# The third up projection with one matmul for high and low inputs

## The edit

The third up projection takes the wide form: per tile one 512-column matmul of the high weights with the high and low inputs and one 256-column matmul of the low weights with the high inputs; per unit ScalarE copies one sum out of the bank (`copy_high`) and VectorE adds the other (`scaled_sum`). From the second quad of this stage POOL makes the low weights of slots 0, 1 and 2, and VectorE those of slot 3; before, POOL made slots 0 and 2.

```diff
-POOL_SLOTS |= {name: ((), (0, 2)) for name in ("up0", "up1", "up2")}
+POOL_SLOTS |= {"up0": ((), (0, 2)), "up1": ((), (0, 2)), "up2": ((), (0, 1, 2))}
 
-WIDE = ("up0", "up1")
+WIDE = ("up0", "up1", "up2")
```

## The computation

```python
xn = rmsnorm_2(h, g_ffn[i])
u = causal_depthwise_conv(xn @ w_up[i], conv_w[i], conv_b[i])   # 1024 -> 2 * 2816
gate, val = jnp.split(u, 2, axis=-1)
h = h + (jax.nn.gelu(gate) * val) @ w_down[i]
```

## Baseline

| | before |
|---|---|
| median of 3 runs | 933.09 us (932.97 to 933.99) |
| profiled execution | 936.74 us, its span 935.0 us |
| TensorE matmul busy (PE) | 916.9 us (98%), 6898 matmuls |
| VectorE busy (DVE) | 667.6 us (71%) |
| ScalarE busy (ACT) | 552.3 us (59%) |
| GpSimd busy (POOL) | 173.5 us (19%) |
| granted TensorE clock, mean over the span | 0.995 of full speed |

### Profiler output for the unedited kernel

One profiled execution on the slowest core, in us unless ns is written; L12 is line 12 of the kernel. 1 busy time (PEld: TensorE's weight loads), 2 busy tenths in 40 slices (PEclk: granted clock), 3 DMA queues, 4 the chain that ended last, 5 costly groups with the idle time before them and its releaser, 6 DMA issues.

```text
span 935.0 us, 19813 instructions
## 1 busy us (share of the span) xinstructions
PE 916.9 (98%) x6898; PEld 865.6 (93%) x6898; DVE 667.6 (71%) x1296; ACT 552.3 (59%) x938; POOL 173.5 (19%) x94
## 2 busy tenths in 40 slices
PE   8999999999999999999999999999999999999996
PEld 7999888889998999988888999989999999999996
DVE  6886887786547665788778755787468877785566
ACT  7356776664435556576676545466557666664453
POOL 2320544420000002044443000000203444410000
PEclk9999999999999999999999999999999999999998
DMA  7557765567533544466556653444335655566521
GB/s 276 173 178 218 241 203 184 190 213 263 168 135 106 165 137 136 138 223 204 193 186 213 218 177 135 137 158 136 117 104 186 198 184 180 189 216 205 176 92 46
DMA packets 46329, 163.51 MB, mean 175 GB/s; under 512 B 5010, under 2 KB 9618, under 8 KB 46277
## 3 DMA queue, kind: packets, MB, share of 16 engines
q1 hardware_dynamic: 41704, 158.19, 51.4%
q10 hardware_dynamic: 4573, 4.62, 1.8%
HBM read 161.71 MB, written 3.44 MB: 177 GB/s over the span
## 4 chain that ended last, share of the span: by engine, by line
PE 84%; DVE 6%; issue 5%; ACT 2%; DMA 1%; POOL 1%; SPq 0%; DVEq 0%; ACTq 0%; POOLq 0%
PE psum L1349 17%; PE psum L1370 17%; PE psum L1371 16%; PE psum L1372 16%; PE psum L1350 8%; DVE wl L872 2%; PE psum L1481 1%; PE psum L1483 1%; PE psum L1484 1%; PE psum L1591 1%; DMA raw<-in_even_in 1%; PE psum L1566 1%; ACT wh L534 1%; PE psum L1554 1%; ACT work L712 0%
## 5 line engine op out<-in xcount | busy, mean ns | idle before, releaser
L534 ACT ACTIVATE wh<-raw 128x1024 fp32r<-128x1024 f32 (+2 forms) x270 | 301.1, 1118 | 166.3 <-PE psum L1372 155.0
L872 DVE TENSOR_TENSOR wl<-raw,wh 128x1024 fp32r<-128x1024 f32 (+2 forms) x204 | 272.3, 1339 | 83.7 <-ACT wh L534 83.2
L475 POOL TENSOR_TENSOR wl<-raw,wh 128x1024 fp32r<-128x1024 f32 x66 | 160.0, 2425 | 620.6 <-ACT wh L534 620.6
L1349 PE MATMUL psum<-xs,wh 128*128 128x512 f32 x704 | 247.1, 397 | 0.3 <-POOL wl L475 0.3
L1370 PE MATMUL psum<-xs,wh 128*128 128x256 f32 x800 | 229.7, 287 | 4.3 <-DVE wl L872 2.6
L1371 PE MATMUL psum<-xs,wh 128*128 128x256 f32 x800 | 226.2, 283 | 0.0
L1372 PE MATMUL psum<-xs,wl 128*128 128x256 f32 x800 | 226.2, 283 | 0.0
L1350 PE MATMUL psum<-xs,wl 128*128 128x256 f32 x704 | 196.4, 279 | 0.0
L1370 PE MATMUL psum<-ys,wh 128*128 128x256 f32 x672 | 190.9, 284 | 0.1
L1371 PE MATMUL psum<-ys,wh 128*128 128x256 f32 x672 | 190.1, 283 | 0.0
L1372 PE MATMUL psum<-ys,wl 128*128 128x256 f32 x672 | 190.1, 283 | 0.0
(11 more groups left out here) (212 smaller groups left out, 1008.7 us busy)
## 6 DMA issues: line engine op xcount, KB each, us to landing
raw<-in_up SPq DMA_DIRECT2D x132, 512.0 KB, 3.3
raw<-in_down SPq DMA_DIRECT2D x48, 704.0 KB, 4.3
raw<-in_qkv SPq DMA_DIRECT2D x48, 512.0 KB, 3.3
raw<-in_even_in SPq DMA_DIRECT2D x16, 512.0 KB, 4.0
raw<-in_out SPq DMA_DIRECT2D x16, 512.0 KB, 3.4
raw<-in_ple SPq DMA_DIRECT2D x8, 640.0 KB, 3.9
raw<-in_even_out SPq DMA_DIRECT2D x8, 512.0 KB, 3.3
toeplitz_dram<-table_dram ACTq DMA_DIRECT2D x1, 2048.0 KB
```

What stands on the lines that cost most here:

```text
L475: nc.gpsimd.tensor_tensor(low, raw[:, s, 0:tiles * P], high.bitcast(f32), ALU.subtract)\
L534: nc.scalar.activation(split_weights(q, s, tiles * P)[0], raw[:, s, 0:tiles * P], ACT.Copy).then_inc(hi_ready, 1)
L872: nc.vector.tensor_tensor(low, raw[:, s, 0:tiles * P], high.bitcast(f32), ALU.subtract).then_inc(lo_ready[s], 1)
L1349: nc.tensor.matmul(bank, wh[:, s, w], inputs(t), start=first, stop=False)
```

## Measured

Slower: a run takes 1.0% more time than it did.

The kernel with the change takes 943.49 us (942.48 to 945.38, 4 runs) beside 933.35 us before (932.97 to 933.99, 4 runs). The ratio is 1.0101 with a 95% interval of [1.0081, 1.0121]: 10.1 us slower, where 928.4 us and faster was forecast.

The account below looks back on a forecast made before the run. The prediction took TensorE to bound the third up projection, with VectorE, ScalarE and POOL staying under it. A saving of 4.7 us, expected nearly whole, gave 933.1 - 4.7 = 928.4 us, range 927.2 to 931.0 us.

Parts of the forecast that it names:

- That TensorE bounded the stage before, and that the wide form saves 4.7 us there: Third up projection: TensorE, busy all 98.00 us, needs 0.013 us less per tile over 352 tiles, about 126.4 to 121.7 us.
- The prices of the added and moved steps: Third up projection: ScalarE copy 0.383 us, VectorE add 0.428 us per unit; ten low parts, VectorE 1.22 us, POOL 2.41 us.
- That TensorE keeps the pace because VectorE with 106 us and ScalarE with 103 us of work stay under its 121.7 us: Third up projection: busy sums rise from about 99.6 (VectorE) and 85.6 us (ScalarE), yet stay under TensorE's time.
- That four banks and four weight slots let VectorE fall behind: Third up projection: these buffers let VectorE fall some units behind before TensorE waits; no time given.
- strongest rival: Third up projection: VectorE's 106 us busy, 13 and some 10 us waits make 129 us; kernel about 936 us; slower: 0.08.

## Looking back

### Why the prediction was wrong

**The main cause.** The wide form made TensorE faster, as forecast, and made the stage slower, because its extra VectorE add lengthened a cycle of hand-overs between VectorE and ScalarE beyond TensorE's own time. The convolution of each unit goes to and fro: VectorE scales the unit's sum, ScalarE makes the last tap from that, VectorE adds the two other taps, and only then comes to the next pair. In the third layer both units of a pair go through it, the gate half and the value half. The add stands before each scaling, so its 0.55 to 0.57 us (start to start) is in the cycle four times per quad of four units. With the change a quad took 12.13 us where TensorE needs 11.06 us. With the add alone left out the kernel took 930.04 us beside 934.32 us for the kernel before; with it, 943.49 us beside 933.35 us. With every step of the change kept and only the value half's taps moved one pair later on both engines, TensorE was back at 11.06 us per quad and the stage at 122.2 us instead of 130.2 us; the kernel took 933.8 us beside 934.01 us, since behind the stage a wait of TensorE of 3.0 us and, in the profiled execution, a lower clock after it (about 1.7 us, an estimate from its mean of 0.72 over 6 us) took the gain back.

**That TensorE bounded the stage before, and that the wide form saves 4.7 us there: right.** With copy and add left out the stage took 122.2 us, 4.6 us less than 126.8 us, and the kernel 928.74 us.

**The prices of the added and moved steps: right.** The copy took 0.368 us (forecast 0.383), the add 0.427 us (0.428), a low part (the subtraction that makes a unit's low weights) 1.216 us on VectorE and 2.404 us on POOL (1.22 and 2.41).

**That TensorE keeps the pace because VectorE with 106 us and ScalarE with 103 us of work stay under its 121.7 us: this is the step that failed.** The sums were not too low. At the changed kernel's rates (74.92 and 68.37 of 98 us) VectorE was busy about 99.5 us and ScalarE 90.8 us of the stage's 130.2 us. But a sum of busy times sets the pace only if the engine need never stand still, and here ScalarE's last tap waited for VectorE's scaling in every unit, and VectorE's taps for ScalarE's in three of four. With VectorE relieved of all its low parts in the stage, busy 50.64 instead of 56.71 of 75 us, a quad still took 12.09 us. In the order that repaired the stage VectorE was busy 63.73 of 75 us and TensorE lost nothing there.

**That four banks and four weight slots let VectorE fall behind: right for a while, and beside the point.** Until 732 us TensorE ran on without idle time. A buffer pays for a delay that ends, and this one came back in every quad.

**What was expected of the other side.** The forecast named this mechanism as its strongest rival, 129 us for the stage, and gave slower a chance of 0.08. The stage took 130.2 us. So its size for the stage was about right; what was wrong is that it was held unlikely, because the sums of busy times were trusted over the order of the steps. Its other fault is that it had no term for the end of the stage. There VectorE still had scalings to do and the down projection's first low parts to make: its last scaling of the stage began at 841.1 us, 10 us after TensorE's last tile, where before the change it had been 3 us, and TensorE waited 2.7 and 3.3 us. So the rival was priced at about 936 us and the kernel took 943.49 us: 130.2 - 126.8 = 3.4 us in the stage, 6.0 us behind it, and 0.7 us of the 10.1 us that the profiles do not place.

**That POOL's third low part could be at fault** is what TensorE's waits suggest (3.5 us for POOL's low parts in the stage), and it is not so. With it undone the kernel took 945.59 us beside 934.32 us, and with POOL's third low part in the narrow form 934.38 us beside 934.32 us. POOL was late because ScalarE's rounding was late, and ScalarE because its taps waited for VectorE: in 75 us of the changed kernel POOL waited 30.7 us for rounded weights and ScalarE's last taps 23.2 us for VectorE's scaling.

### What to carry to other kernels

Before a step is added to two engines that hand work to and fro, write down the cycle: each step, each wait, and the way between the engines (0.32 us for a round trip here), and compare its length with the pace of the engine that should set it; a sum of busy times can be 13% under that pace (106 of 121.7 us here) and the cycle over it. It matters where in the cycle new work stands. A low part of 1.22 us more per quad, done while ScalarE made its tap, cost 0.15 us; four adds of 0.55 to 0.57 us, each ahead of a hand-over, made the cycle longer than TensorE's time. Filling a wait may also only move it to the next place: moving VectorE's taps alone left a quad at 12.08 us, and the stage had its saving when both engines' orders were changed together. Price the end of a stage as well, where an engine that has fallen behind holds up the next stage at once.

### What the runs showed of the hardware

A matmul of 512 fp32r columns and one of 256 take 0.346 us together, three of 256 take 0.359 us, with all their weight loads, both at the full clock: one weight load and one matmul less are worth only 0.013 us.

In the changed kernel TensorE's records show 2.82 us of idle time in 98 us, while it started 6% fewer matmuls than it could (531 instead of 567); the count of matmuls in a window was the better measure of its pace.

Waits of TensorE of about 3 us at the start of the down projection were in some executions followed by a lower granted clock: 0.72 of full speed from 832 to 838 us after a wait of 3.0 us (matmuls of 256 columns started 0.21 us apart instead of 0.12 us), and 0.50 to 0.55 from 841 to 847 us after one of 3.28 us in another kernel. In the changed kernel it stayed at 1.00 after a wait of 3.29 us.

Between the end of a VectorE record and the start of the ScalarE record that waited for it lay 0.17 us, and 0.15 us on the way back (at 760.41 and 761.15 us of the changed kernel).
